# Modulation weights read unsplit: plain float32 products on four column quarters

### What is the reference?

```python
def adaln(cond, w, b):
    mod = jax.nn.silu(cond) @ w + b          # w: 2048 x 12288
    return mod.reshape(cond.shape[0], N_MOD, D_MODEL)

mod_x = adaln(c, w_ada[l], b_ada[l])
mod_c = adaln(c_ctx[None, :], w_ada[l], b_ada[l])
pc = split_projection(modulate(ctx, norm1_g[l], mod_c[:, 0], mod_c[:, 1]) @ w_in[l])
px = split_projection(modulate(x, norm1_g[l], mod_x[:, 0], mod_x[:, 1]) @ w_in[l])
...
x_mid = x + mod_x[:, 2][:, None, :] * mix_x
ffn_x = conv_ffn(modulate(x_mid, norm2_g[l], mod_x[:, 3], mod_x[:, 4]), ...)
new_x = x_mid + mod_x[:, 5][:, None, :] * ffn_x
```

### What was edited?

The modulation products no longer wait for the split: TensorE reads the raw slot itself, in float32, with `cond` as a stationary block of 32 columns (two conditions and 30 columns of zeros). Product k goes to the array's column quarter k mod 4 and to the 32 PSUM partitions of that quarter; each quarter accumulates four of the 16 row blocks, and `pick`, now 128 rows, sums the four. ScalarE and VectorE no longer touch these weights; TensorE frees the slot. The queue of loads waits on a counter of its own in these stretches. ScalarE copies 128 rows in place of four. The row norms of the first stage lie behind whole items, and two constants are loaded later.

```diff
@@ -68,8 +68,8 @@
 TWO_PI = (6.28125, 0.0019350051879882812, 3.019916050561733e-07)
 PI = 3.1415925
-STEPS = (ADA_FIRST + ADA_REST + SHARED_STEPS + 2 * ALONE_PAIRS + 3 * 4 + 4
-         + 3 * FF_CHUNKS + DEPTH_2 * (2 * Z2_PAIRS + 4 + 4))
+EARLY_STEPS = SHARED_STEPS + 2 * ALONE_PAIRS
+LATE_STEPS = 3 * 4 + 4 + 3 * FF_CHUNKS + DEPTH_2 * (2 * Z2_PAIRS + 4 + 4)
 def columns(*named):
...
@@ -188,12 +190,14 @@
         a2_lo = sb(stack, "a2_lo", [P, KT, T], F32R)
-        cond = sb(stack, "cond", [P, KT, 4], F32R)
+        over = ExitStack()
+        cond = sb(over, "cond", [P, KT, 32])
+        over.close()
+        const3 = sb(stack, "const3", [P, 512])
         first = ExitStack()
         const1 = sb(first, "const1", [P, K1_W])
         over = ExitStack()
         x_in = sb(over, "x_in", [P, 2, NB, D])
-        cond_f = sb(over, "cond_f", [P, KT, 2])
         junk = sb(over, "junk", [P, D])
         aff = sb(over, "aff", [P, 2, 2, T])
         over.close()
...
@@ -354,14 +362,30 @@
         @block.sync
         def _(sp):
-            def step(i):
+            def load(at, j, free, count):
+
+                sp.wait_ge(free, count)
+                sp.dma_start(raw[:, j % RING].rearrange("p k n -> p (k n)"), stream[at]).then_inc(landed[j % RING], 16)
+
+            def steps(n, at0, free, count0, free_before, before0):
+
+
+                def step(i):
+                    for j in range(UNIT):
+                        load(i * UNIT + (at0 + j), j, free, i * UNIT + (count0 + j + 1))
                 for j in range(UNIT):
-                    src = stream[i * UNIT + j]
-
-                    sp.wait_ge(split, i * UNIT + j + 1)
-                    sp.dma_start(raw[:, j % RING].rearrange("p k n -> p (k n)"), src).then_inc(landed[j % RING], 16)
-
-            repeat(sp, 0, STEPS, step)
+                    if j < RING:
+                        load(at0 + j, j, free_before, before0 + j + 1)
+                    else:
+                        load(at0 + j, j, free, count0 + j + 1)
+                repeat(sp, 1, n, step)
+
+            ada0, ada1 = ADA_FIRST * UNIT, (ADA_FIRST + ADA_REST) * UNIT
+            early, late = EARLY_STEPS * UNIT, (EARLY_STEPS + LATE_STEPS) * UNIT
+            steps(ADA_FIRST, 0, ada_used, 0, ada_used, 0)
+            steps(EARLY_STEPS, ada0, split, 0, ada_used, ada0)
+            steps(ADA_REST, ada0 + early, ada_used, ada0, split, early)
+            steps(LATE_STEPS, ada1 + early, split, early, ada_used, ada1)
         @block.gpsimd
...
@@ -473,19 +499,19 @@
                 at.hu += n * 2 * UNIT
                 at.items = [n0 + n, n1 + n]
-            def ada_product(hu, s, item, js):
+            def ada_product(at_, s, item, js):
                 for j in js:
                     if j == 0:
                         pe.wait_ge(acc_empty[s], item * 2 + 2)
-                    pe.wait_ge(split, hu + (j + RING + 1))
+                    pe.wait_ge(landed[j % RING], at_ * (16 // RING) + 16 * (j // RING + 1))
                     for kk in range(2):
-                        for w in (w_hi, w_lo):
-                            mm = pe.matmul(acc[0:4, 2 * s, :], cond[:, 2 * j + kk, :], w[:, j % RING, kk],
-                                           start=j + kk == 0 and w is w_hi,
-                                           stop=j == UNIT - 1 and kk == 1 and w is w_lo)
-                    mm.then_inc(used, 1)
+                        k = 2 * j + kk
+                        quarter = slice(32 * (k % 4), 32 * (k % 4) + 32)
+                        mm = pe.matmul(acc[quarter, 2 * s, :], cond[:, k, :], raw[:, j % RING, kk],
+                                       start=k < 4, stop=k >= KT - 4)
+                    mm.then_inc(ada_used, 1)
             def ada_pick(s, item, turn_):
...
@@ -493,21 +519,20 @@
                 pe.wait_ge(acc_empty[s], item * 2 + 4)
                 pe.wait_ge(cols_used[s], turn_ + 1)
                 for q in range(4):
-                    mm = pe.matmul(acc[:, 2 * s + 1, 2 * q:2 * q + 2], mod_row[0:4, s, q * P:(q + 1) * P],
-                                   part2("pick")[0:4, :], start=True, stop=True)
+                    mm = pe.matmul(acc[:, 2 * s + 1, 2 * q:2 * q + 2], mod_row[:, s, q * P:(q + 1) * P],
+                                   part2("pick"), start=True, stop=True)
                 mm.then_inc(cols_full[s], 1)
             def ada(n):
-                hu0, items, turn0 = at.hu, list(at.items), at.ada
+                items, turn0 = list(at.items), at.ada
                 def pair(i):
                     for s in range(2):
-                        ada_product(i * (2 * UNIT) + (hu0 + s * UNIT), s, i + items[s], range(UNIT))
+                        ada_product(i * (2 * UNIT) + s * UNIT, s, i + items[s], range(UNIT))
                     for s in range(2):
                         ada_pick(s, i + items[s], i + turn0)
                 repeat(pe, 0, n, pair)
-                at.hu += n * 2 * UNIT
                 at.items = [m + n for m in items]
                 at.ada += n
...
@@ -1075,20 +1099,15 @@
                 read(n - 1, 1)
                 at.items = [m + n for m in at.items]
-            def mod_rows(hu_end, s):
-                item_done(hu_end)
-                copy(mod_row[0:4, s, :], acc[0:4, 2 * s, :]).then_inc(acc_empty[s], 2)
+            def mod_rows(item, s):
+                act.wait_ge(ada_used, RING + (item + 1) * UNIT)
+                copy(mod_row[:, s, :], acc[:, 2 * s, :]).then_inc(acc_empty[s], 2)
             def ada(n, pieces):
-                hu0, at.hu = at.hu, at.hu + n * 2 * UNIT
-                for i in range(n):
-                    hu = i * (2 * UNIT) + hu0
-                    for s, js in enumerate((range(UNIT + RING), range(UNIT + RING, 2 * UNIT))):
-                        for j in js:
-                            high(hu, j)
-                            if i * 2 * UNIT + j in pieces:
-                                pieces[i * 2 * UNIT + j]()
-                        mod_rows(hu + (s + 1) * UNIT, s)
+                for item in range(2 * n):
+                    mod_rows(item, item % 2)
+                    if item in pieces:
+                        pieces[item]()
                 at.items = [m + n for m in at.items]
             def turned(g, hi):
...
@@ -1144,9 +1163,9 @@
             act.wait_ge(const_in, 32)
-            act.activation(cond_f[:], vec("cond").rearrange("p (k c) -> p k c", c=2), ACT.Silu).then_inc(cond_hi, 1)
-            act.wait_ge(cond_hi, 1)
-            copy(cond[:, :, 0:2], cond_f[:]).then_inc(cond_hi, 1)
+            act.wait_ge(cond_zero, 1)
+            act.activation(cond[:, :, 0:2], vec("cond").rearrange("p (k c) -> p k c", c=2), ACT.Silu
+                           ).then_inc(cond_ready, 1)
             def row_squares(m):
...
@@ -1654,15 +1662,11 @@
                    wide(vec("b_ada")[:, bass.ds(k, 4)], 2)).then_inc(cols_used[s], 1)
             def ada(n, pieces):
-                hu0, turn0 = at.hu, at.ada
-                for i in range(n):
-                    for j in range(2 * UNIT):
-                        low(i * (2 * UNIT) + hu0, j)
-                        if i * 2 * UNIT + j in pieces:
-                            pieces[i * 2 * UNIT + j]()
-                    for s in range(2):
-                        ada_add(i * 8 + (8 * turn0 + 4 * s), s, i + turn0)
-                at.hu += n * 2 * UNIT
+                turn0 = at.ada
+                for item in range(2 * n):
+                    ada_add(4 * (2 * turn0 + item), item % 2, item // 2 + turn0)
+                    if item in pieces:
+                        pieces[item]()
                 at.items = [m + n for m in at.items]
                 at.ada += n
...
@@ -1863,7 +1865,6 @@
                     tt(state[:, n], state[:, n], ALU.add, heads(work[:, 3, :], 4)).then_inc(work_empty[3], 1)
                     dve.drain()
                     before = state[:, 0]
-                rest(2 * u)
                 if u + 1 < len(units):
                     grow_use = [at.take(g) for g in range(3)]
                     grow(u + 1)
...
@@ -2492,15 +2489,17 @@
              for n in (32, 16, 8)]
     k2 = {
         "ident": np.eye(P),
+        "pick": s % 32 == np.arange(2),
+        "fold": (s % HI == np.arange(HI)) & (s < 2 * HI),
+    }
+    k3 = {
         "causal": np.concatenate([mask[:, 0, 0:P], mask[:, 1]], axis=1),
         "freq": np.broadcast_to(np.concatenate(freqs), (P, 56)),
-        "pick": (s % 2 == np.arange(2)) & (s < 4),
-        "fold": (s % HI == np.arange(HI)) & (s < 2 * HI),
     }
     def packed(where, parts):
         return np.concatenate([np.asarray(parts[n], np.float32).reshape(P, -1) for n in where], axis=1)
-    return packed(K1, k1), packed(K2, k2)
+    return packed(K1, k1), packed(K2, k2), packed(K3, k3)
 def kernel(**inputs):
```

(57 more changed lines are left out.)

### Where does the old version spend its time?

The page is one execution under the profiler, slowest core; times in us unless marked ns, Lnnn a source line. Parts: engine busy times, 40 slices in busy tenths (PEclk is TensorE's granted clock), DMA queues, the critical chain, the costliest instruction groups (busy, mean ns, idle before and its releaser), DMA issues.

```text
span 3626.3 us, 40521 instructions
## 1 busy us (share of the span) xinstructions
PE 3246.4 (90%) x14232; PEld 2480.1 (68%) x14232; DVE 1917.1 (53%) x2366; ACT 1556.1 (43%) x1888; POOL 32.5 (1%) x30
## 2 busy tenths in 40 slices
PE   5799989885779999899999997999959989997797
PEld 1477766643348877688888885778747767885675
DVE  5522256466764445555655656554365445454643
ACT  5521234454564443544444443544343344443433
POOL 0000001000000000000000000000000000000000
PEclk8999999997889999999999998999979999998899
DMA  8522234353465545355555553555304535550343
GB/s 294 200 99 92 87 126 141 123 184 135 162 214 195 187 168 180 133 191 185 174 190 185 174 191 127 205 180 182 109 24 178 193 138 177 180 187 11 128 159 122
DMA packets 152289, 572.00 MB, mean 158 GB/s; under 512 B 17008, under 2 KB 17008, under 8 KB 150640
## 3 DMA queue, kind: packets, MB, share of 16 engines
q1 hardware_dynamic: 149760, 545.33, 43.5%
q0 software_dynamic: 2416, 25.14, 1.8%
HBM read 568.30 MB, written 2.10 MB: 157 GB/s over the span
## 4 chain that ended last, share of the span: by engine, by line
PE 83%; DVE 8%; ACT 4%; DMA 2%; issue 2%; DVEq 1%; ACTq 0%; POOL 0%; SPq 0%; POOLq 0%
PE acc L434 23%; PE acc L435 23%; PE acc L436 23%; PE acc L485 3%; DVE w_lo L1592 3%; PE work L419 3%; DMA raw<-in_stream 1%; ACT w_hi L1032 1%; PE work L1019 1%; PE acc L496 1%; PE work L861 1%; PE work L635 1%; DVE z L1592 0%; DVE a_lo L1592 0%; PE work L897 0%
## 5 line engine op out<-in xcount | busy, mean ns | idle before, releaser
L1592 DVE TENSOR_TENSOR w_lo<-raw,w_hi 128x1024 fp32r<-128x1024 f32 x1040 | 1268.9, 1236 | 1203.5 <-ACT w_hi L1032 1197.2
L1032 ACT ACTIVATE w_hi<-raw 128x1024 fp32r<-128x1024 f32 x1040 | 1088.8, 1058 | 1507.1 <-PE acc L436 1377.8
L434 PE MATMUL acc<-w_hi,a_hi 128*128 128x512 f32 x3616 | 1453.2, 402 | 77.4 <-DVE w_lo L1592 38.9
L435 PE MATMUL acc<-w_lo,a_hi 128*128 128x512 f32 x3616 | 1437.9, 398 | 0.0
L436 PE MATMUL acc<-w_hi,a_lo 128*128 128x512 f32 x3616 | 1436.9, 397 | 0.0
L434 PEld LDWEIGHTS acc<-w_hi,a_hi 128*128 128x128 f32 x3616 | 688.1, 190 | 250.7 <-issue 30.8
L436 PEld LDWEIGHTS acc<-w_hi,a_lo 128*128 128x128 f32 x3616 | 687.6, 190 | 162.7
L435 PEld LDWEIGHTS acc<-w_lo,a_hi 128*128 128x128 f32 x3616 | 688.2, 190 | 161.5 <-issue 3.1
L485 PE MATMUL acc<-w_hi,cond 128*4 128x512 f32 x384 | 169.6, 442 | 71.8 <-DVE w_lo L1592 70.1
L485 PE MATMUL acc<-w_lo,cond 128*4 128x512 f32 x384 | 167.2, 435 | 0.0
L485 PEld LDWEIGHTS acc<-w_hi,cond 128*4 128x4 f32 x384 | 35.0, 91 | 164.4 <-DVE w_lo L1592 115.4
(11 more groups left out here) (322 smaller groups left out, 1856.1 us busy)
## 6 DMA issues: line engine op xcount, KB each, us to landing
raw<-in_stream SPq DMA_DIRECT2D x1040, 512.0 KB, 3.4
ple<-in_w_ple POOLq DMA_DIRECT2D x2, 2048.0 KB, 8.8
uq<-in_w_uq POOLq DMA_DIRECT2D x2, 1728.0 KB, 8.7
ukv<-in_w_ukv POOLq DMA_DIRECT2D x2, 1536.0 KB, 13.1
x_in<-in_x POOLq DMA_DIRECT2D x1, 2048.0 KB, 12.0
x_in<-in_ctx POOLq DMA_DIRECT2D x1, 2048.0 KB, 17.7
bound<-in_bounds POOLq DMA_DIRECT2D x1, 2048.0 KB, 6.9
h<-in_x POOLq DMA_DIRECT2D x1, 2048.0 KB, 8.1
```

Source lines behind the costliest of these rows:

```text
L434: pe.matmul(to, own, w_hi[:, slot, kk], start=start and kk == 0, stop=False)
L435: pe.matmul(to, own, w_lo[:, slot, kk], start=False, stop=False)
L1032: return act.activation(to, of, ACT.Copy)
L1592: return dve.tensor_tensor(to, a, b, op)
```

### How fast was the old version?

| | before |
|---|---|
| median of 3 runs | 3626.93 us (3626.11 to 3632.98) |
| span of the profiled execution | 3626.3 us |
| TensorE busy | 3246.4 us (90%), 14232 matmuls |
| VectorE busy | 1917.1 us (53%) |
| ScalarE busy | 1556.1 us (43%) |
| modulation matmuls, L485 | 336.8 us busy, 768 records |
| w_lo of all half units, L1592 | 1268.9 us, 1040 times |
| w_hi of all half units, L1032 | 1088.8 us, 1040 times |
| mean granted TensorE clock | 0.947 of full speed |
| HBM traffic | 157 GB/s over the span |

### What did the forecast say?

The prediction took DMA transfers to nearly fill the start, and transfers plus softmax latency to end the attention step. Start 20, scans 36 and attention 33, less 8 for the clock, gave 81 us off: 3546 us, range 3490 to 3600.

### What happened to the run time?

The kernel now needs 1.2% less time.

The kernel after the change took 3589.99 us (median of four runs, 3579.98 to 3593.26) against 3626.78 us (3626.11 to 3632.98) for the kernel before on the same chip. The ratio is 0.9883, with a 95% interval of 0.9868 to 0.9897: 37 us or 1.2% faster. The forecast was 3546 us, inside a range of 3490 to 3600.

A forecast was written before the change was run, and what follows sets the result against it.

The forecast's parts named there:

- The start: First 150 us, transfers nearly filling the DMA engines: slots released after one TensorE pair instead of copy and subtraction, 20 us off.
- The scans: Eight scan units of 20.7 us: less product work and most w_lo stops gone, 4.5 us off each, 36 us in all.
- Attention: 16 steps of 8.8 us: without VectorE's subtraction each ends at transfers plus softmax latency, about 6.7 us; 33 us off.
- The clock: In attention TensorE idles more and its granted clock, 0.85 already, may fall: 8 us given back.
- The other side: Modulation products: quarters run one after another, TensorE gains 188 us, perhaps 90 hidden, about 3720 us; slower given 0.09.

### Why the direction was right and the gain half of what was forecast

**The main cause.** The kernel became 37 us faster (3627 to 3590) because TensorE multiplies the modulation weights straight from their slot, on four column quarters that work side by side: four half units take it 1.85 us, where the split parts took 3.70 us. Eight plain float32 products of 512 columns, which those 1.85 us hold, take 6.98 us on one quarter. With one quarter, and all else as in the change, the kernel took 3673.8 us in one run, where the kernel before took 3634.7 on the same chip. So the quarters decide the sign. By the profile 34.7 of the 39.4 us by which the spans differ are TensorE's busy time, and its idle time is nearly as long as before: the waits for the split and for ScalarE's copies went, and waits for loads came in their place. For the split had also been a second ring: with it removed only four half units are held, and TensorE waits for loads in scan and attention.

**The start, forecast 20 us: right, 19.2.** The sum took a slot freed sooner and a transfer rate that could rise towards that of the first 40 us, 338 GB/s. The stretch went from 141.0 to 121.8 us and the rate from 289 to 332 GB/s, with the transfers 90% busy, so that little more could come off there. The profiles of all four kernels with the four quarters give 121.4 to 125.6 us, the two with the split 141.0 and 144.2. With all products on one quarter it took 136.8 us. What the moved row norms and the constants that are loaded later did to this stretch was not tried.

**The scans, forecast 36 us: 10 came.** This is the step that failed. The forecast said that a unit would fall by 4.5 us from 20.7, because the products shrink and eight loads need only 12.4 us at the full rate. The 20.7 us were one short interval; the seven intervals of the kernel before average 22.5, and the granted clock was 1.00 in the short one and 0.93 in the next, of 24.6 us. That alone did not spoil the gain. What did is that a sum of bytes over the rate assumes that the queue can work through the whole unit. It can't with four slots and two groups of four half units with only about a microsecond of other products between: the second group waits for each of its four loads, and later the queue stands still behind four full slots, inside 11.9 us in which TensorE does other work. The unit came out at 21.7 us, its transfers at 199 GB/s. With the same eight half units laid in four groups of two the unit took 17.8 us, and the kernel took 3564.4 us, 26 us less. Hardly a group waited then, and the unit was 4.7 us under the 22.5 of before, about what the forecast took off. Those 26 us are the missing term.

**What was overlooked: the split's copies were lookahead.** The kernel before gave a raw slot back once it was split, so that up to four half units stood in the copies and four more in the raw slots. With that alone taken away (slots held until TensorE had used them, the split still done) the kernel before rose from 3634.7 to 3693.9 us on its chip. If the change lost as much by its depth, which no run shows by itself, its other effects gained about 100 us (3694 to 3590). The comparison with one quarter gives the quarters 84 of them; some 20 are left between the split at held slots and plain float32 on one quarter, an estimate across chips.

**Attention, forecast 33 us: 19.7 came.** The forecast took VectorE's 4.9 us of subtraction for the cost of a step, and for the step after the change 6.7 us, transfers (6.2 us for four loads) with the softmax chain's latency nearly on top of each other. Both were wrong. Before the change TensorE was idle for 29.4 of the 146.6 us, and 28.9 of them ended with ScalarE's copy of the modulation rows, which stood behind four of the split's copies; for VectorE's part its weight loads waited 1.1 us. With 69 us of idle subtractions given back to VectorE the stretch took 124.2 us and the kernel 3586 us. This wait is read from the trace; what its removal alone is worth was not tried. After the change TensorE is idle for as long (28.9 us), now for loads, and the 19.7 us are in the main its busy time, 117.2 us before and 98.0 after, with the modulation products at 73.7 and 55.1. The step was 7.9 us (126.9 over 16), in pairs of 15.9: the first group of a pair finds four full slots, the second, 4.5 us later, waits for loads. Eight loads need 12.4 us at 338 GB/s, so that an estimated 3.5 us of a pair go by in which the queue does less than it could. With half-sized loads the stretch took 99.7 us instead of 126.9, which shows the loads on the path. Whether smaller groups would help here as in the scan was not tried.

**The clock, forecast 8 us lost: 9.5 were, elsewhere, so that the size is luck.** TensorE's granted clock in attention did not fall but rose, from 0.86 over the 147 us of before to 0.92 over the 127 us after, though TensorE was busy for about the same share (80% and 77%). In stretches whose arithmetic the change leaves alone 9.5 us were given back: 4.6 in the first projections, 0.4 ahead of the attention, 4.5 behind it. Behind the attention the profiled runs with the changed code took 2556.8 to 2560.0 us, five of them, and the two with the old code 2552.4 and 2549.0; the first projections took 539.5 to 541.8 us against 535.8 and 536.1. What does that was not tried and stays open.

**The other side, 3720 us if the quarters ran in turn:** they did not, and with all products sent to one quarter the time was 3674. The forecast let waits hide about 95 of the 188 us that it took TensorE to gain (3627 + 188 less 95 is 3720); only 39 us stayed, 3674 against 3635 for the kernel before on that chip. The forecast's price was high, 0.95 us a product where 0.87 was measured, and TensorE's modulation records cover 344 us there against 223 before the change, 121 more, while TensorE's idle time fell from 380 us to 292.

The Trainium skill bears on the quarters. Its page "TensorE: Matmul & The Clock Gate", section "Measured speedup vs the span model", gives 2.38 times for three column tiles of 32 columns by 512; the ratio of 3.8 for four tiles of 128 rows by 32 columns, in plain float32, agrees with it in kind and is nearer to the number of tiles. Its page "FP8 and Floating Point Precision", section "TensorE Precision Notes", says that true float32 takes four passes through the array; the traces agree, with 0.87 us a product in plain float32 on one quarter and 0.23 us from start to start in float32r, 3.8 times less.

### What carries over to other kernels?

When a stage between load and use is removed, count the buffers that go with it: the copies that it wrote were lookahead, and a ring of four then fills, and its queue stands, in any stretch in which the consumer does other things for longer than four loads take (11.9 us against 6.2 here). Before a load-bound time is forecast as bytes over rate, lay the consumer's groups beside the slots; a group as large as the ring, with another right behind it, makes the queue idle and the consumer wait by turns; smaller groups, spread over the scan unit, gave 26 us here. A busy share of 73% (VectorE in the attention before) does not make an engine the bound; here the same busy time was put back and cost nothing. What ended the idle time of the engine that binds says more: for TensorE it was a small ScalarE copy in 28.9 of 29.4 us, queued behind larger ones.

### What did the hardware show that was not expected?

Four plain float32 products on four column quarters, 128 x 32 by 512 columns, take together little longer than one: 0.93 us (eight in 1.85) where one quarter needs 0.87 for each. A single half unit, two products on two quarters, takes 1.05 us by its records. The records overlap in the page: 768 of 697 ns mean are 181.6 us busy, so that mean times count says nothing of the cost there.
